# Output weights of the mixer: the first two tiles split in the attention's stage, the next two into gate buffers

## The edit

The attention's stage now also loads, casts and subtracts tiles 0 and 1 of w_out: SyncE issues the loads at the start of the stage, ScalarE casts both tiles after step m = 3 of the 16 steps of its main loop, GpSimd subtracts behind its preparation of masks. Their buffers live until the end of the output stage and lie where the input product's weights lay. In the output stage tiles 2 and 3 are loaded first and go into the gate buffers 0 and 1; tiles 4 and 5 take the buffers of 0 and 1, and so on. ScalarE casts tiles 2 and 3 after all eight input tiles of the first token half, not in the middle of them, and TensorE waits for one input tile at a time and for no weights before its first product.

```diff
-def mixer_out_ffn(c, d, work, xs):
+class OutWeights:
+
+
+    def __init__(self, c, st, d):
+        self.c, self.d = c, d
+        self.raw = [c.sb(st, f"o_raw{h}", [P, KT * P]) for h in range(2)]
+        self.hi = [c.sb(st, f"o_hi{h}", [P, KT * P], F32R) for h in range(2)]
+        self.lo = [c.sb(st, f"o_lo{h}", [P, KT * P], F32R) for h in range(2)]
+
+    def signals(self):
+        self.loaded, self.hi_s, self.lo_s = (self.c.sem(n) for n in ("wo_first_loaded", "wo_first_hi", "wo_first_lo"))
+
+    def sync(self, sp):
+        for n in range(2):
+            sp.dma_start(self.raw[n][:, :], self.d["w_out_2"][n]).then_inc(self.loaded, 16)
+
+    def scalar(self, act):
+        act.wait_ge(self.loaded, 32)
+        for n in range(2):
+            self.c.nc.scalar.copy(self.hi[n][:, :], self.raw[n][:, :]).then_inc(self.hi_s, 1)
+
+    def gpsimd(self, pool):
+        for n in range(2):
+            pool.wait_ge(self.hi_s, n + 1)
+            self.c.nc.gpsimd.tensor_tensor(self.lo[n][:, :], self.raw[n][:, :], f32(self.hi[n][:, :]), ALU.subtract)\
+                .then_inc(self.lo_s, 1)
+        pool.wait_ge(self.lo_s, 2)
+
+
+def mixer_out_ffn(c, d, work, xs, first_out):
...
         i_raw, i_hi, i_lo = (c.sb(st, n, [P, KT * P], dt) for n, dt in (("i_raw", F32), ("i_hi", F32R), ("i_lo", F32R)))
-        o_raw = [c.sb(st, f"o_raw{h}", [P, KT * P]) for h in range(2)]
-        o_hi = [c.sb(st, f"o_hi{h}", [P, KT * P], F32R) for h in range(2)]
-        o_lo = [c.sb(st, f"o_lo{h}", [P, KT * P], F32R) for h in range(2)]
+        o_raw, o_hi, o_lo = first_out.raw, first_out.hi, first_out.lo
         r = c.sb(st, "relu", [P, T])
...
+        def wo_parts(n):
+            return (g_hi[n - 2], g_lo[n - 2]) if n in (2, 3) else (o_hi[n % 2], o_lo[n % 2])
+
+        def buffer_free(n):
+            return n - 3 if n in (4, 5) else n - 1
...
                 def load_wo(n):
-                    if n >= 2:
-                        sp.wait_ge(wo_lo_s, n - 1)
+                    if n >= 4:
+                        sp.wait_ge(wo_lo_s, n - 3)
                     sp.dma_start(o_raw[n % 2][:, :], d["w_out_2"][n % KT]).then_inc(wo_loaded[n % 2], 16)
...
-                load_wo(0)
-                load_wo(1)
+                load_wo(2)
+                load_wo(3)
                 load_i(0)
-                for n in range(2, 6):
+                for n in range(4, 6):
                     load_wo(n)
...
                 for h in range(2):
-                    sp.wait_ge(wo_lo_s, N)
+                    sp.wait_ge(wo_lo_s, N - 2)
                     sp.dma_start(o_raw[h][:, :], d["w_ff2"][h]).then_inc(o_loaded[h], 16)
...
                 def weights_wo(n):
-                    pool.wait_ge(wo_hi_s, n + 1)
-                    if n >= 2:
-                        pool.wait_ge(wo_done, n - 1)
-                    nc.gpsimd.tensor_tensor(o_lo[n % 2][:, :], o_raw[n % 2][:, :], f32(o_hi[n % 2][:, :]),
-                                            ALU.subtract).then_inc(wo_lo_s, 1)
+                    hi, lo = wo_parts(n)
+                    pool.wait_ge(wo_hi_s, n - 1)
+                    if n >= 4:
+                        pool.wait_ge(wo_done, buffer_free(n))
+                    nc.gpsimd.tensor_tensor(lo[:, :], o_raw[n % 2][:, :], f32(hi[:, :]), ALU.subtract)\
+                        .then_inc(wo_lo_s, 1)
...
-                weights_wo(0)
-                weights_wo(1)
+                weights_wo(2)
+                weights_wo(3)
                 weights_i(0)
-                for n in range(2, 6):
+                for n in range(4, 6):
                     weights_wo(n)
...
                     ks = slice(k * P, (k + 1) * P)
-                    return three_products(nc, bank(n), o_hi[n % 2][:, ks], o_lo[n % 2][:, ks],
+                    hi, lo = wo_parts(n)
+                    return three_products(nc, bank(n), hi[:, ks], lo[:, ks],
                                           m_hi[:, k, span[n // KT]], m_lo[:, k, span[n // KT]], k == 0, k == KT - 1)
...
                 def mixer(n):
-                    pe.wait_ge(wo_lo_s, n + 1)
+                    pe.wait_ge(wo_lo_s, n - 1)
                     if n >= 4:
...
-                pe.wait_ge(wo_lo_s, 2)
                 for k in range(KT):
...
                 def weights_wo(n):
-                    act.wait_ge(wo_loaded[n % 2], 16 * (n // 2) + 16)
-                    if n >= 2:
-                        act.wait_ge(wo_done, n - 1)
-                    nc.scalar.copy(o_hi[n % 2][:, :], o_raw[n % 2][:, :]).then_inc(wo_hi_s, 1)
+                    act.wait_ge(wo_loaded[n % 2], 16 * (n // 2))
+                    if n >= 4:
+                        act.wait_ge(wo_done, buffer_free(n))
+                    nc.scalar.copy(wo_parts(n)[0][:, :], o_raw[n % 2][:, :]).then_inc(wo_hi_s, 1)
...
-                for k in range(HALF):
+                for k in range(KT):
                     split(0, k)
-                weights_wo(0)
-                weights_wo(1)
-                for k in range(HALF, KT):
-                    split(0, k)
+                weights_wo(2)
+                weights_wo(3)
                 weights_i(0)
...
                         take_root(0)
-                    if n + 2 < N:
+                    if 4 <= n + 2 < N:
                         weights_wo(n + 2)
...
-def mixer_in(c, d, x_hi, x_lo, z, lru, q_hi, q_lo, make):
+def mixer_in(c, d, x_hi, x_lo, z, lru, q_hi, q_lo, weights, make):
...
     with ExitStack() as st:
-        raw = [c.sb(st, f"w_raw{i}", [P, KT * P]) for i in range(2)]
-        w_hi = [c.sb(st, f"w_hi{i}", [P, KT * P], F32R) for i in range(2)]
-        w_lo = [c.sb(st, f"w_lo{i}", [P, KT * P], F32R) for i in range(2)]
+        raw = [weights[0][:, i, :] for i in range(2)]
+        w_hi = [weights[1][:, i, :] for i in range(2)]
+        w_lo = [weights[1][:, 2 + i, :] for i in range(2)]
         g_raw = c.sb(st, "gate_raw", [P, 2 * LRU_T * P])
...
-def window_attention(c, q_hi, q_lo, kv, o):
+def window_attention(c, q_hi, q_lo, kv, o, first_out):
...
         k, v = kv[:, 0, :], kv[:, 1, :]
+        first_out.signals()
         with nc.Block() as block:
+            @block.sync
+            def _(sp):
+                first_out.sync(sp)
+
             @block.gpsimd
...
                 nc.gpsimd.memset(v_pad[:, 0:FRONT], 0.0).then_inc(prep, 1)
+                first_out.gpsimd(pool)
...
                         exp(m + AHEAD)
+                    if m == 3:
+                        first_out.scalar(act)
                 output(QT - 1)
...
         c.end_stage()
-        with ExitStack() as mixer:
+        with ExitStack() as outer, ExitStack() as mixer:
+            with ExitStack() as early:
+                in_weights = c.sb(early, "in_weights", [P, 2, KT * P]), c.sb(early, "in_parts", [P, 4, KT * P], F32R)
+            first_out = OutWeights(c, outer, d)
             with ExitStack() as early:
...
                 u_hi, u_lo = (c.sb(st, n, [P, KT, T2], F32R) for n in ("u_hi", "u_lo"))
-                mixer_in(c, d, tiles_of(u_hi, 0, 0, T2), tiles_of(u_lo, 0, 0, T2), work, lru, q_hi, q_lo,
+                mixer_in(c, d, tiles_of(u_hi, 0, 0, T2), tiles_of(u_lo, 0, 0, T2), work, lru, q_hi, q_lo, in_weights,
                          lambda st, total: Norm(c, st, tiles_of(xs, 0, 0, T2), KT, T2, lambda k: c.col("g_pre_mix", k),
                                                 hi=u_hi, lo=u_lo, total=total, temps=[work[:, i, :] for i in range(5)]))
-            window_attention(c, q_hi, q_lo, work, work)
-        c.end_stage()
-        mixer_out_ffn(c, d, work, xs)
+            window_attention(c, q_hi, q_lo, work, work, first_out)
+            mixer.close()
+            c.end_stage()
+            mixer_out_ffn(c, d, work, xs, first_out)
```

## What the kernel has to compute

```python
attn = sliding_window_attention_with_sinks(q, k, v, sinks)   # 8 heads of 64
rec = gelu(yr) * rg_lru(causal_depthwise_conv(xr))           # 512 wide
mix = concatenate([attn, rec], axis=-1) @ w_out              # 1040x1024 @ 1024x1024
h = h + rmsnorm_2(mix, g_post_mix)
u = rmsnorm_2(h, g_pre_ffn)
f = square(relu(u @ w_ff1)) @ w_ff2                          # 1024 -> 4096 -> 1024
h = h + rmsnorm_2(f, g_post_ffn)
return h[:, 16:]                                             # without the 16 meta tokens
```

## Where the time went without the edit

| what | value |
|---|---|
| median of 3 runs | 2779.69 us |
| profiled execution: time, its span | 2781.77 us, 2780.0 us |
| TensorE busy over the span | 2406.4 us (87%) |
| VectorE, ScalarE, GpSimd busy | 1477.4, 864.8, 524.5 us |
| granted TensorE clock over the span | 0.916 of full |
| attention's last matmul begins, output product's first | 1921.88 us (16 in one row), 1936.19 us |
| cast of a w_out tile, subtraction (16 each, median) | 1.052 us, 2.393 us |

### One profiled run, no edit

The page is one execution under the profiler, slowest core; times in us unless marked ns, Lnnn a source line. Parts: engine busy times, 40 slices in busy tenths (PEclk is TensorE's granted clock), DMA queues, the critical chain, the costliest instruction groups (busy, mean ns, idle before and its releaser), DMA issues. The chain is left out here.

```text
span 2780.0 us, 32000 instructions
## 1 busy us (share of the span) xinstructions
PE 2406.4 (87%) x11657; PEld 2039.6 (73%) x11657; DVE 1477.4 (53%) x2426; ACT 864.8 (31%) x1293; POOL 524.5 (19%) x299
## 2 busy tenths in 40 slices
PE   2868926998869999999999467977999999999996
PEld 1656925887757888888888366976778888888885
DVE  6349885665244555555555676246283334433346
ACT  2135633554222222222222135357441112111121
POOL 0100002221212222222221011101422222222222
PEclk8977557999989999999999679989999999999997
DMA  6002400000311111111110010101211111111101
GB/s 246 21 16 74 154 15 23 12 11 1 121 46 38 46 45 45 45 57 56 45 45 30 1 53 23 39 1 39 99 54 46 53 45 45 53 45 53 45 30 61
DMA packets 42678, 137.49 MB, mean 49 GB/s; under 512 B 5584, under 2 KB 9840, under 8 KB 42480
## 3 DMA queue, kind: packets, MB, share of 16 engines
q1 hardware_dynamic: 42608, 136.57, 14.3%
HBM read 130.79 MB, written 5.77 MB: 49 GB/s over the span
## 5 line engine op out<-in xcount | busy, mean ns | idle before, releaser
L1409 DVE SCALAR_TENSOR_TENSOR x<-down,mod,x 128x512 f32<-128x512 f32 x352 | 241.1, 751 | 247.7 <-PE down L406 247.7
L404 PE MATMUL down<-g_hi,o_hi 128*128 128x512 f32 (+1 forms) x880 | 342.1, 389 | 13.3 <-issue 11.0
L405 PE MATMUL down<-g_lo,o_hi 128*128 128x512 f32 (+1 forms) x880 | 341.0, 387 | 0.0
L406 PE MATMUL down<-g_hi,o_lo 128*128 128x512 f32 (+1 forms) x880 | 340.9, 387 | 0.0
L1932 DVE TENSOR_TENSOR relu<-relu 128x1024 f32<-128x1024 f32 x32 | 39.6, 1237 | 330.9 <-ACT relu L1793 330.9
L404 PEld LDWEIGHTS down<-g_hi,o_hi 128*128 128x128 f32 x880 | 167.0, 190 | 47.8 <-issue 11.4
L405 PEld LDWEIGHTS down<-g_lo,o_hi 128*128 128x128 f32 x880 | 167.0, 190 | 33.3
L406 PEld LDWEIGHTS down<-g_hi,o_lo 128*128 128x128 f32 x880 | 166.8, 190 | 33.4
L404 PE MATMUL up<-m_hi,i_hi 128*128 128x512 f32 x480 | 187.3, 390 | 1.4 <-DVE m_lo L1920 1.4
L405 PE MATMUL up<-m_lo,i_hi 128*128 128x512 f32 x480 | 186.8, 389 | 0.0
L406 PE MATMUL up<-m_hi,i_lo 128*128 128x512 f32 x480 | 186.8, 389 | 0.0
(11 more groups left out here) (385 smaller groups left out, 5375.5 us busy)
## 6 DMA issues: line engine op xcount, KB each, us to landing
ada<-in_ada_w SPq DMA_DIRECT2D x32, 512.0 KB, 3.4
i_raw<-in_w_ff SPq DMA_DIRECT2D x32, 512.0 KB, 3.4
o_raw<-in_w_ff SPq DMA_DIRECT2D x32, 512.0 KB, 3.5
u_raw<-in_f_w_u SPq DMA_DIRECT2D x22, 512.0 KB, 4.2
v_raw<-in_f_w_v SPq DMA_DIRECT2D x22, 512.0 KB, 5.6
o_raw<-in_f_w_out SPq DMA_DIRECT2D x22, 512.0 KB, 3.5
ada_row<-in_ada_rows SPq DMA_DIRECT2D x16, 512.0 KB, 9.0
o_raw<-in_w_out SPq DMA_DIRECT2D x16, 512.0 KB, 3.4
```

The lines of the kernel that those rows point to most:

```text
L404: nc.tensor.matmul(out, w_hi, x_hi, start=start, stop=False)
L405: nc.tensor.matmul(out, w_hi, x_lo, start=False, stop=False)
L406: return nc.tensor.matmul(out, w_lo, x_hi, start=False, stop=stop)
L1409: nc.vector.scalar_tensor_tensor(to, out[t % 2][:, ch, :], c.mod[:, GT_F + t:GT_F + t + 1], to, ALU.mult, ALU.add).then_inc(added, 1)
```

## Forecast, written ahead of the run

It took TensorE at the output stage to be bound by splitting output-weight tiles: 8.5 + 4.5 + 2.6 = 15.6 us won, less 3 us in the attention, net 12.6 us, giving 2767 us, range 2763 to 2773.

## Timing with the edit

The edit hardly moved the run time (-0.41%).

The changed kernel took 2770.52 us, the median of 6 runs (2767.43 to 2771.59), beside 2780.35 us for the kernel before (6 runs, 2779.45 to 2785.03). The medians lie 9.8 us apart, the means 11.5 us. The ratio of the means is 0.9959, 95% interval 0.9948 to 0.9969: 8.6 to 14.5 us faster. The profiled execution has a span of 2769.4 us, after 2780.0 us.

The account below looks back on a forecast made before the run.

Parts of the forecast that it names:

- First product 8.5 us earlier: Head of the output stage: first product waits for one cast and one subtraction, starting near 1927.7 instead of 1936.19, 8.5 us.
- The stop of 4.5 us before tile 2 and its slow products, 2.6 us: Output stage: tiles 2 and 3 in own buffers remove TensorE's second stop, 4.5 us, and one half-clock stretch, 2.6 us.
- The slow products at the start of tiles 0 and 1 stay as they are: Output stage: the first half-clock stretch of TensorE's products was left unchanged, with no gain counted for it.
- the sum is 15.6 us: Output stage: total gain from the earlier first product, the removed second stop and its half-clock stretch, before the attention's price.
- Tile 4 ready with about 1 us to spare: Output stage: tile 4, needed some 11 us after tile 2 starts, is ready with about 1 us to spare by ScalarE's order.
- The fear that the stop would only move from tile 2 to tile 4: Output stage, part of the slower case: the wait moves to tile 4 with its clock loss; slower overall had chance 0.02.
- The attention pays 3 us, less than half of the 6.9 us of added work: Attention: two ScalarE casts and two subtractions cost about 6.9 us in full, of which 3 us remain.
- slack would swallow over half: Attention: idle time was to absorb over half of the 6.9 us of added work, leaving 3 us.
- the two causes it named: Attention: two casts of about 1.05 us on busy ScalarE, and two subtractions beside which VectorE can stall.
- Net 12.6 us: Whole kernel: 15.6 us gained in the output stage less 3 us paid in the attention.
- the last one: After the output products: everything follows TensorE's tiles (sums, roots, residual), so the gain is carried to the end.

## Review

### Why the prediction was right, and what it left out

The main cause of the gain: TensorE no longer waits for the split of output weights, which ends on GpSimd, at the head of the output product, neither for tiles 0 and 1 nor for tile 2. Behind the seam between attention and output product that is worth 16.3 us (116.5 us to the last root spread before, 100.2 us after), and the attention pays 2.7 us of it back (91.4 to 94.2 us).

- **First product 8.5 us earlier: right.** It was forecast at one cast and one subtraction of an input tile behind the seam; it came 1.39 us behind the seam (1931.26 to 1932.65 us) where it had been 9.90 us. With tiles 0 and 1 split in the attention and no gate buffers used the same 1.4 us was measured, with the gate buffers alone 10.8 us: this part belongs to the early split.
- **The stop of 4.5 us before tile 2 and its slow products, 2.6 us: right.** In the changed kernel tile 2 follows without a gap. With the gate buffers alone the stop was gone too, and the stage 6.2 us shorter; with the early split alone an idle time of 5.24 us stayed (3.85 us in the same view of the kernel before), with products of 0.43 us behind it. This part belongs to the gate buffers, and the two add: 6.6 and 6.2 us alone, net of the attention, for 13.6 us together.
- **The slow products at the start of tiles 0 and 1 stay as they are, so the sum is 15.6 us: not quite.** Tiles 0 and 1 took 12.64 us from their first product to tile 2 (1932.65 to 1945.29), where their products had taken 13.26 us (1936.19 to 1949.45). After a wait of 3.85 us TensorE began at full clock, fell to half clock by 1933.77 and ran so until 1936.75; after 12.34 us it began slow and stayed so until 1942.10. With these 0.6 us the sum is 16.2 us, beside 16.3 us measured. They are not sure: without the subtractions in the attention, the first product behind the same wait of 3.85 us began at half clock (0.80 us instead of 0.50 us), and the stage behind the seam took 101.3 us beside 100.2 us.
- **Tile 4 ready with about 1 us to spare: right.** Its low part ended 0.75 us before its first product. The fear that the stop would only move from tile 2 to tile 4 did not come true: with the gate buffers alone, no idle time stood in front of any later output product up to 1985 us.
- **The attention pays 3 us, less than half of the 6.9 us of added work: right, with both causes at work.** That slack would swallow over half was a guess that no row carried, so the closeness of 2.7 us to 3 us is in part luck; the two causes it named are borne out. With the casts alone the attention took 92.5 us, with the subtractions alone 93.4 us, with both 94.2 us, against 91.4 us. Beside GpSimd's subtractions (4.68 us) two small operations of VectorE took 2.25 and 2.33 us; with the casts alone the same two took 0.17 and 0.15 us. The Trainium skill says on the page "SBUF — State Buffer", section "Who interferes with whom": "A DVE instruction with two SBUF inputs contends with a GpSimd instruction that reads SBUF", and, of VectorE's modes that use both of its ports, that whoever issues first gets the shared pair for the whole instruction. The trace agrees with the first: a sum of two 128x4 tiles took 2.33 us and ended with the second subtraction, while, with the subtractions alone, a softmax operation that takes one of its inputs from PSUM kept its 0.48 us beside them. The other stalled operation, of 2.25 us, negates a single tile and ended with the first subtraction; in which mode it ran no row shows.
- **Net 12.6 us: more than the medians (9.8 us) and the means (11.5 us) show, inside the interval of the ratio (8.6 to 14.5 us).** The step that failed is the last one, that what is won behind the seam, less the price in the attention, is carried to the end and nothing else moves. By stages the change made 13.6 us, and the profiled span fell by 10.6 us: 2.3 us were already lost when the attention began (0.6 us ahead of the mixer's input stage, 1.7 us in it), 0.7 us behind the last root spread. In that input stage TensorE ran at half clock after a pause of 2.1 us where it had run at full clock before, which is 1.2 of the 1.7 us. The new places of the buffers alone do not bring this: with only them changed TensorE ran at full clock there, and the kernel took 2781.15 us, beside 2781.18 us before. All four profiles with work in the attention show 225.3 or 225.4 us there, the three without show 223.6, 223.6 and 224.1; why is open, since the work of that stage is the same in all of them.

### What to carry to other kernels

Look for the first use of a buffer ring behind a stage boundary: there the load, cast and subtraction stand in line before the first product, and again before the first reuse; each of these two waits needs its own remedy, an earlier split for the one and an extra buffer that is idle at that time for the other. The earlier split is not free even on engines with idle time: it was paid here where ScalarE's order and VectorE beside GpSimd sat on the attention's chain, 2.7 us for 6.7 us of work (1.98 and 4.68). A wait on TensorE is worth more than its length when products behind it run at half clock: 2.6 us on top of 4.5 us here.

### What the runs showed of the hardware that was not expected

- The stall of VectorE does not go by its own work: operations that take 0.15 to 0.17 us alone took 2.25 and 2.33 us, each until one subtraction of about 2.36 us had ended, and one of 0.15 us, a subtraction of two 128x4 tiles, slipped in at its usual length where the one subtraction of GpSimd ended and the next began.
- The same pause can cost clock or not: in the mixer's input stage a pause of TensorE of 2.10 us was followed by products at full clock in the kernel before and one of 2.11 us by products at half clock in the changed kernel, which made ScalarE's later work there 1.2 us later. The length of the pause does not tell the two apart: with the gate buffers alone, and with only the places changed, a pause of 2.11 us was followed by full clock. These are rows of the timeline and, below each, the busy time of 6 us around it, with the granted clock third from the end (1.00 and 0.72); first of the kernel before, then of the changed one:

```profile
1669.43 0.43 PE L404 MATMUL gate_ps<-xc_parts,gate_hi 128*128 128x348 f32 x1 [2.10 <-ACT lru_temps L2222]
```

```profile
1668.70:1674.70 6.00, 5.11 (x30) 4.79 (x31) 1.08 (x1) 5.22 (x9) 1.24 (x1) 1.00 0.26 90
```

```profile
1670.35 0.57 PE L404 MATMUL gate_ps<-xc_parts,gate_hi 128*128 128x348 f32 x1 [2.11 <-ACT lru_temps L2254]
```

```profile
1669.30:1675.30 6.00, 4.95 (x21) 4.65 (x22) 0.00 (x0) 4.20 (x8) 1.55 (x1) 0.72 0.28 90
```
